# Moving twelve modulation tiles into the state-space stage of a hybrid decoder layer, with an earlier residual load and a longer activation ring

**Trace summary.** The page is one execution under the profiler, slowest core; times in us unless marked ns, Lnnn a source line. Parts: engine busy times, 40 slices in busy tenths (PEclk is TensorE's granted clock), DMA queues, the critical chain, the costliest instruction groups (busy, mean ns, idle before and its releaser), DMA issues.

```text
span 2567.5 us, 37404 instructions
## 1 busy us (share of the span) xinstructions
PE 2364.4 (92%) x14200; PEld 1994.6 (78%) x14200; DVE 1525.8 (59%) x2017; ACT 1074.4 (42%) x1341; POOL 182.0 (7%) x137
## 2 busy tenths in 40 slices
PE   6799997588779599999999988999999999999996
PEld 2499997456549598888888877888888888888885
DVE  0477765534457667777786766545555555555555
ACT  1366686211134333544555544444433333333333
POOL 0000000356400100000000121000000000000000
PEclk8899999789979899999999999999999999999998
DMA  9854546478777543666668788855766666666662
GB/s 387 360 180 180 180 164 213 140 287 308 278 287 255 182 161 132 203 203 203 217 217 290 259 311 303 275 185 187 255 235 236 230 225 240 233 241 230 243 230 98
DMA packets 150872, 593.48 MB, mean 231 GB/s; under 512 B 11852, under 2 KB 77780, under 8 KB 90872
## 3 DMA queue, kind: packets, MB, share of 16 engines
q1 hardware_dynamic: 141712, 540.98, 59.5%
q0 software_dynamic: 9072, 51.31, 5.5%
HBM read 546.44 MB, written 45.80 MB: 231 GB/s over the span
## 4 chain that ended last, share of the span: by engine, by line
PE 82%; DMA 8%; DVE 6%; issue 1%; ACT 1%; SPq 1%; POOL 0%; DVEq 0%; ACTq 0%; POOLq 0%
PE ps L538 78%; DVE sb L1408 4%; DMA sb<-in_w_ada 3%; DMA a_dram<-sb 3%; PE ps L575 3%; DVE sb L1411 1%; DVE sb L1414 1%; DMA sb<-rows_dram 0%; DMA sb<-in_xT 0%; SPq L450 0%; DVE sb L1421 0%; POOL sb L2166 0%; SPq L462 0%; PE ps L938 0%; PE ps L541 0%
## 5 line engine op out<-in xcount | busy, mean ns | idle before, releaser
L538 PE MATMUL ps<-sb,sb 128*128 128x512 f32 (+4 forms) x13002 | 2215.7, 332 | 134.5 <-DVE sb L1408 72.4
L538 PEld LDWEIGHTS ps<-sb,sb 128*128 128x128 f32 x13002 | 1943.3, 191 | 451.4 <-issue 111.8
L1408 DVE TENSOR_TENSOR sb<-sb,sb 128x2048 fp32r<-128x2048 f32 (+12 forms) x613 | 1032.8, 1703 | 440.8 <-ACT sb L1094 402.3
L1094 ACT CAST sb<-sb 128x2048 fp32r<-128x2048 f32 x340 | 648.3, 1907 | 509.8 <-PE ps L538 509.6
L1408 DVE TENSOR_TENSOR sb<-sb,ps 128x256 f32<-128x256 f32 (+3 forms) x193 | 93.7, 490 | 327.1 <-ACT sb L1328 132.8
L1328 ACT COPY sb<-ps 128x256 f32<-128x256 f32 x128 | 47.9, 374 | 383.4 <-PE ps L538 383.4
L575 PE MATMUL ps<-sb,sb 128*32 128x512 f32 x768 | 118.4, 705 | 28.6 <-DMA sb<-in_w_ada 20.0
L2166 POOL TENSOR_TENSOR sb<-sb,sb 128x1024 f32<-128x1024 f32 (+1 forms) x59 | 107.3, 1834 | 36.5 <-DVE sb L1644 12.7
L1414 DVE SCALAR_TENSOR_TENSOR sb<-sb,sb,sb 128x288 f32<-128x288 f32 (+3 forms) x192 | 86.8, 475 | 21.4 <-ACT sb L1272 3.6
L1320 ACT COPY sb<-ps 128x512 f32<-128x512 f32 x64 | 66.3, 1148 | 42.6 <-DMA g_dram<-sb 42.6
L575 PEld LDWEIGHTS ps<-sb,sb 128*32 128x32 f32 x768 | 19.1, 118 | 74.5 <-DMA sb<-in_w_ada 47.5
(11 more groups left out here) (168 smaller groups left out, 606.5 us busy)
## 6 DMA issues: line engine op xcount, KB each, us to landing
sb<-in_peer_u SPq DMA_DIRECT2D x128, 1024.0 KB, 5.1
sb<-in_peer_v SPq DMA_DIRECT2D x128, 1024.0 KB, 5.3
sb<-in_w_ada SPq DMA_DIRECT2D x96, 1024.0 KB, 7.7
sb<-in_w_in SPq DMA_DIRECT2D x52, 1024.0 KB, 4.8
sb<-in_w_out SPq DMA_DIRECT2D x16, 1024.0 KB, 5.6
sb<-in_w_q SPq DMA_DIRECT2D x16, 1024.0 KB, 4.8
a_dram<-sb SPq DMA_DIRECT2D x128, 128.0 KB, 5.2
g_dram<-sb SPq DMA_DIRECT2D x8, 2048.0 KB, 12.9
```

Of the source, the lines that this page charges most:

```text
L538: return pe.matmul(out, l, r, start=start, stop=stop)
L1094: act.copy(whi[:, slot % 2], wring[:, slot]).then_inc(sem("hi_ready"), 1)
L1408: return dve.tensor_tensor(out, x, y, op)
```

**Old kernel.**

| what | before |
|---|---|
| median of 3 runs | 2569.95 us (2561.11 to 2572.51) |
| profiled execution: time, span | 2569.21 us, 2567.5 us |
| TensorE busy (matmul) | 2364.4 us (92% of the span) |
| TensorE weight load, overlapping it | 1994.6 us (78%) |
| VectorE busy | 1525.8 us (59%) |
| ScalarE busy | 1074.4 us (42%) |
| GpSimd busy | 182.0 us (7%) |
| HBM traffic | 592.24 MB, 231 GB/s over the span |
| mean granted TensorE clock | 0.958 of full speed |

**Reference program.**

```python
mod = (jax.nn.silu(c) @ w_ada + b_ada)[:, None, :]
sh1, sc1, g1, sh2, sc2, g2 = jnp.split(mod, 6, axis=-1)
hm = rmsnorm(x, norm1_w) * (1 + sc1) + sh1
m, states = mixer(hm, ...)                 # w_in, conv, SSD scan + gated DeltaNet scan, norms, w_out
x = x + g1 * m
hf = rmsnorm(x, norm2_w) * (1 + sc2) + sh2
x = x + g2 * peer(hf, peer_w_q, peer_sub_keys, peer_u, peer_v)
```

**Modification.** The last 12 tiles of the modulation are taken out of the tail: three groups (`ada_ssd`) stand in the SSD stage, the loop works on the 48 tiles after them, and VectorE adds the first 12 results ahead of the loop. For the sample states the keys and queries are laid out in a zeroed tile of 64 blocks of 16 columns (32 before) by GpSimd ahead of the loop instead of by VectorE behind it; the sums leave TensorE in two halves of a bank and need two transposes instead of one. The residual `xT` is reloaded ahead of both halves of the sample states instead of between them. The ring `z` has four places instead of three, in the space of `qst`.

```diff
@@ -53,7 +53,7 @@
 T_GATE = T_CONV + N_CONV
 T_ADA2 = T_GATE + N_GATE
 T_OUT = T_ADA2 + N_ADA2
-T_REST = T_ADA2 + 48
+N_SSD = N_ADA2 - 48
 T_Q = T_OUT + N_OUT
 T_U = T_Q + N_Q
 
...
@@ -300,10 +301,10 @@
         gst = (gst0, gst1)
         left[0] = tmp_off + 5888
         qkp, vn, ksm, vsm = take(64), take(64), take(64), take(64)
-        vrow, skr, egk = take(128, parts=64), take(128), take(64)
+        vrow, skr, egk = take(128, parts=64), take(2, 128), take(64)
         assert left[0] <= tmp_off + 6700
         gsk = (view(br_off, 32, 128), view(xT_off, 32, 128))
-        kqz = view(br_off + 4096, 64, 32)
+        kqz = view(cv_off + TB * T, 64, 16)
         gvb = view(cv_off + TV * T, 16, 128)
 
 
...
@@ -360,6 +360,7 @@
         qst_off = left[0]
         qst = take(SLOTS, TP)
         assert left[0] <= xT_off
+        z = view(qst_off, SLOTS, TP)
         qTs = view(oh_off, 16, TS)
 
         ug = (view(sk_off, D), view(work_off, D))
@@ -433,10 +434,11 @@
             four(a["w_ada"], lo_ready, L_OUT, t0=N_FIRST)
             for half in (1, 0):
                 if half == 0:
+                    tiles(a["w_ada"], gemm_done, T_ADA2, N_SSD, t0=N_FIRST, first=1)
                     sp.wait_ge(sem("m_exp"), 3)
                 for h in range(4):
                     sp.dma_start(gsk[half][:, 8 * h:8 * h + 8, :], gdn_s_in[:, 4 * half + h]).then_inc(sem("ld_gsk"), 16)
-            tiles(a["w_ada"], gemm_done, T_ADA2, N_ADA2, t0=N_FIRST, first=1)
+            tiles(a["w_ada"], gemm_done, T_ADA2, N_ADA2, t0=N_FIRST, first=N_SSD // SLOTS)
             four(a["w_out"], gemm_done, T_OUT)
 
             sp.wait_ge(sem("gdn_free"), 5)
@@ -445,11 +447,10 @@
             for c in range(2):
                 sp.wait_ge(sem(f"sst_stored{c}"), 64)
             sp.wait_ge(sem("skq_ps"), 1)
+            sp.dma_start(xT, a["xT"]).then_inc(sem("ld_x"), 16)
             for half in range(2):
                 for h in range(4):
                     sp.dma_start(gst[half][:, 8 * h:8 * h + 8, :], gdn_s_in[:, 4 * half + h]).then_inc(sem(f"ld_gst{half}"), 16)
-                if half == 0:
-                    sp.dma_start(xT, a["xT"]).then_inc(sem("ld_x"), 16)
             tiles(a["w_out"], lo_ready, L_OUT, N_OUT, first=1)
             tiles(a["w_q"], lo_ready, L_Q, N_Q)
 
@@ -477,7 +478,7 @@
                 if u >= 3:
                     e = u - 3
                     sp.wait_ge(sem("gelu_done"), e + 1 + past("gelu_done"))
-                    sp.dma_start(a["a_dram"][e // 4, :, e % 4 * TP:(e % 4 + 1) * TP], z[:, e % 3, :]).then_inc(sem(f"act_stored{e % 3}"), 16)
+                    sp.dma_start(a["a_dram"][e // 4, :, e % 4 * TP:(e % 4 + 1) * TP], z[:, e % SLOTS, :]).then_inc(sem(f"act_stored{e % SLOTS}"), 16)
                 if u == S_ROWS + 5:
                     sp.wait_ge(sem("hs_ready"), 4)
                     sp.dma_start(a["hs_dram"], hs[0:TS]).then_inc(sem("hs_stored"), 16)
...
@@ -569,10 +570,10 @@
             pe.wait_ge(sem("cond_ready"), 1)
             pe.wait_ge(sem("ld_const"), 16)
 
-            def ada_part(s):
+            def ada_part(s, bank=6):
 
                 for j in range(4):
-                    last = pe.matmul(ps[32 * j:32 * j + 32, 6, :], sT[:, 4 * s + j, :],
+                    last = pe.matmul(ps[32 * j:32 * j + 32, bank, :], sT[:, 4 * s + j, :],
                                      wring[:, s, :, :].rearrange("p (k c) n -> p k (c n)", k=4)[:, j, :],
                                      start=s == 0, stop=s == SLOTS - 1, tile_position=(0, 32 * j))
                 last.then_inc(gemm_done, 1)
@@ -654,7 +655,17 @@
                     last = mm(ps[:, 6, (2 * c + g) * 128:(2 * c + g + 1) * 128], cv[:, TB + g, s], cv[:, TC + g, s])
             last.then_inc(sem("cb_ps"), 1)
 
+            def ada_ssd(g):
+                for s in range(SLOTS):
+                    pe.wait_ge(landed[s], 16 * (T_ADA2 // SLOTS + g + 1))
+                    ada_part(s, 6 if g else 4)
+
+            def turn_ssd(g):
+                ada_turn(N_FIRST // SLOTS + g + 1, (12 + g * SLOTS) * NC)
+
             pe.wait_ge(sem("bt_ready"), 1)
+            pe.wait_ge(sem("norm_sqrt"), 17)
+            ada_ssd(0)
             pe.wait_ge(sem("xw_ready"), 1)
             for g in range(2):
                 last = mm(ps[:, g, :], Bt[:, 0, g * 128:(g + 1) * 128],
@@ -671,10 +682,12 @@
 
             pe.wait_ge(sem("norm_sqrt"), 17)
             pe.wait_ge(sem("h1_ready"), 1)
+            turn_ssd(0)
             for c in range(2):
                 pe.wait_ge(sem("m_ready"), c + 1)
                 if c == 1:
                     pe.wait_ge(sem("y_evac"), 8)
+                    turn_ssd(1)
                 for h in range(HS):
                     hp, q = h // 2, h % 2
                     out = ps[64 * q:64 * q + 64, 4 + hp // 4, (hp % 4) * 128:(hp % 4 + 1) * 128]
@@ -685,11 +698,12 @@
                             last.then_inc(sem("y_ps"), 1)
                 if c == 1:
                     last.then_inc(sem("m_used"), 1)
+                ada_ssd(c + 1)
             pe.wait_ge(sem("ce_ready"), 1)
 
             for h in range(HS):
                 hp, q = h // 2, h % 2
-                out = ps[64 * q:64 * q + 64, 6 + hp // 4, (hp % 4) * 128:(hp % 4 + 1) * 128]
+                out = ps[64 * q:64 * q + 64, hp // 4, (hp % 4) * 128:(hp % 4 + 1) * 128]
                 last = pe.matmul(out, h1T[:, h * 64:(h + 1) * 64], Mb[:, h, :], start=True, stop=True,
                                  skip_group_check=True)
                 if h % 2:
@@ -704,11 +718,12 @@
             def ada(i, j):
 
                 s, n = j % SLOTS, j // SLOTS
-                pe.wait_ge(landed[s], i * 48 + (T_ADA2 // SLOTS * 16 + 16 * n + 16))
+                pe.wait_ge(landed[s], i * 48 + ((T_ADA2 + N_SSD) // SLOTS * 16 + 16 * n + 16))
                 if s == 0 and n:
-                    ada_turn(i * 3 + (N_FIRST // SLOTS + n), (n - 1) * (SLOTS * NC))
+                    ada_turn(i * 3 + ((N_FIRST + N_SSD) // SLOTS + n), (n - 1) * (SLOTS * NC))
                 ada_part(s)
 
+            turn_ssd(2)
             pe.wait_ge(sem("bcs_ready"), 1)
             pe.wait_ge(sem("y_evac"), 24)
             pe.wait_ge(sem("hso_ready"), 2)
@@ -761,7 +776,7 @@
                     last = mm(ps[:, 0, h * 128:(h + 1) * 128], Tt[:, 2 * h, :], Rv[:, 2 * h, :])
                 last.then_inc(sem("vn_ps"), 1)
                 ada(i, 11)
-                ada_turn(i * 3 + (N_FIRST // SLOTS + 3), 2 * SLOTS * NC)
+                ada_turn(i * 3 + ((N_FIRST + N_SSD) // SLOTS + 3), 2 * SLOTS * NC)
                 pe.wait_ge(sem("vn_ready"), i * 2 + 1)
                 for h in range(2):
                     last = mm(ps[:, 1, h * 128:(h + 1) * 128], kd[:, 2 * h, :], VN[:, 2 * h, :])
@@ -788,38 +803,29 @@
                 last.then_inc(sem("s_ps"), 1)
 
 
-            def ada_rest(g):
-                for s in range(SLOTS):
-                    pe.wait_ge(landed[s], 16 * (T_REST // SLOTS + g + 1))
-                    ada_part(s)
-                ada_turn((T_REST - T_ADA2 + N_FIRST) // SLOTS + g + 1, g * SLOTS * NC)
-
-            pe.wait_ge(sem("gdn_free"), 5)
             pe.wait_ge(sem("ld_gsk"), 128)
             pe.wait_ge(sem("kq_ready"), 1)
-            for j in range(16):
-                for r in range(4):
-                    state = 16 * r + j
-                    last = pe.matmul(ps[32 * r:32 * r + 32, 2, 0:128], kqz[:, state, :], gsk[state // 32][:, state % 32, :],
-                                     start=j == 0, stop=j == 15, tile_position=(0, 32 * r))
+            for half in range(2):
+                for j in range(8):
+                    for r in range(4):
+                        state = 32 * half + 8 * r + j
+                        last = pe.matmul(ps[32 * r:32 * r + 16, 2, half * P:(half + 1) * P], kqz[:, state, :],
+                                         gsk[half][:, state % 32, :], start=j == 0, stop=j == 7, tile_position=(0, 32 * r))
             last.then_inc(sem("skq_ps"), 1)
-            pe.wait_ge(sem("qkp_ready"), 1)
+            pe.wait_ge(sem("gdn_free"), 5)
             mm(ps[:, 1, 0:64], ones, qkp).then_inc(sem("qk_ps"), 1)
-            ada_rest(0)
-            pe.wait_ge(sem("skr_ready"), 1)
-            tr(ps[:, 2, 128:256], skr).then_inc(sem("skq_ps"), 1)
+            pe.wait_ge(sem("skr_ready"), 4)
+            for half in range(2):
+                last = tr(ps[:, 3, half * P:(half + 1) * P], skr[:, half, :])
+            last.then_inc(sem("skq_ps"), 1)
 
             norm(4)
             norm(4)
             pe.wait_ge(sem("vns_ready"), 1)
-            tr(ps[0:64, 3, 0:128], vn).then_inc(sem("vrow_ps"), 1)
-            ada_rest(1)
-
-            for half in range(2):
-                for h in range(4):
-                    norm(1)
-                if half:
-                    ada_rest(2)
+            tr(ps[0:64, 2, 0:128], vn).then_inc(sem("vrow_ps"), 1)
+
+            for h in range(HG):
+                norm(1)
 
 
```

(89 more changed lines are left out.)

**Outcome.** Faster: a run takes 1.1% less time than it did.

| | before | with the change |
|---|---|---|
| median | 2571.23 us (4 runs, 2561.11 to 2573.47) | 2537.59 us (4 runs, 2536.07 to 2541.98) |
| ratio | 1 | 0.9885, 95% interval 0.9863 to 0.9908 |
| profiled execution: time, span | 2569.21 us, 2567.5 us | 2537.25 us, 2535.7 us |
| mean granted TensorE clock | 0.958 | 0.965 |

The change is 33.6 us (1.3%) faster by the medians, 1.15% by the ratio. Timed a second time on another occasion it had 2540.26 us beside 2564.74 us, ratio 0.9900 (0.9881 to 0.9918). The HBM traffic is the same, 592.24 MB.

The account below looks back on a forecast made before the run. The prediction took the kernel as bound by TensorE, busy for 92% of the span. Its terms, 12 + 4.6 + 10 - 3 = 23.6 us, led from 2570 to 2546 us, with 2531 to 2563 us expected 8 times in 10.

Parts of the forecast that it names:

- The tail: Behind the DeltaNet loop, waits for zeroing, copies and modulation tiles go; VectorE's eight reciprocals then limit: 12 of some 15 us.
- The residual: Before the output projection, VectorE waited 12.79 us for its load and TensorE lost 4.62 us; loading earlier saves 4.6 us.
- The ring: In the expert stage, a fourth place gives one more tile of slack against late stores: 10 of some 15 us.
- The SSD stage and the loop: Three tile groups nearly fit TensorE's SSD-stage gaps; their turns, VectorE's new add and late weights lengthen that stage 3 us.
- The strongest rival: Eight tiles land late, SSD stage and loop grow 25 us, ring gives nothing: near 2583 us; slower overall given 0.07.

**Why the prediction was right, and which of its terms were off.**

The forecast was 2546 us, 23.6 us less than before, as the sum of 12 us in the tail, 4.6 us for the residual, 10 us for the ring and 3 us lost in the SSD stage. Measured were 2537.6 us, 33.6 us less than the kernel before, and 2540.3 us in the second timing, 24.5 us less. The mechanisms were those forecast. That the sum came so near is in part luck: in the traces the tail and the output projection gave 5.9 us more than forecast, the ring some 6 us instead of 10, and the stretch ahead of the SSD stage, for which nothing was forecast, was 2 to 7 us longer in every trace with the moved tiles than in the two without.

**The main cause** is that the last twelve modulation tiles left the tail, together with the layout of the state products' operands in blocks, which GpSimd now does ahead of the loop (the early blocks). In the traces the tail fell from 56.0 to 41.1 us and the output projection from 105.7 to 98.0 us, 22.5 us of the 31.8 us by which the two traces differ. Both figures repeat in the other traces of kernels with these parts to within 0.4 us, but for one trace in which TensorE's clock was low for part of the tail. A kernel with the moved tiles alone, without the ring, the early blocks and the new place of the residual, has a tail of 46.8 us and a projection of 98.5 us: the tiles, with blocks of 16 columns instead of 32, carry 9.2 and 7.2 us of the gain, and the early blocks 5.7 us more. That split is read from traces: by the medians the moved tiles alone gained 7.5 us (ratio 0.9975, 0.9954 to 0.9995) and the early blocks with the residual's new place 9.8 us more.

**The tail (12 us forecast, 14.9 measured).** The forecast took VectorE's eight reciprocals of the heads as the floor and cut 15 us to 12. The cut was the mistake: the reciprocals were already back to back before the change, one every 2.24 us, and all the work ahead of them moved. The first and the third reciprocal of the tail (the third is the first of the heads) before:

```profile
720.01 1.80 DVE L1421 RECIPROCAL sb<-sb 128x264 f32<-128x264 f32 x1 [0.56 <-ACT sb L1057]
...
730.99 1.80 DVE L1421 RECIPROCAL sb<-sb 128x264 f32<-128x264 f32 x1 [3.98 <-ACT sb L1057]
```

and the third after:

```profile
721.88 1.80 DVE L1428 RECIPROCAL sb<-sb 128x264 f32<-128x264 f32 x1 [0.15 <-DVE sb L1421]
```

The first comes 8.65 us after the loop's last product (714.73 - 706.08) instead of 19.75 (720.01 - 700.26). From it to the first of the heads it is 7.15 us instead of 10.98, since ScalarE no longer waits 5.08 us for tiles between the two kinds of norm. The two are the whole 14.9 us: from the first of the heads to the projection it is 25.29 us in both.

**The residual (4.6 us forecast, 7.6 measured).** That TensorE's stop of 4.62 us would go was right, and its price was too low. Before, TensorE ran at a mean granted clock of 0.77 at the projection's start (12.56 us for 80 products) and again at 0.71 behind the stop (57 products in 9.55 us), so partly at the lower of its two levels, 1.2 GHz, twice; after, 0.74 over the first 9.83 us and 1.00 from then on. At the pace of the undisturbed stretch (96.29 us for 768 products, 0.125 us each) the 57 products are 7.1 us, so the second slow start cost 2.4 us beside the stop. The windows of these products before (columns: from and to, us, busy us and instructions of TensorE, its weight load, VectorE, ScalarE and GpSimd, granted clock, DMA share, GB/s):

```profile
756.28:768.84 12.56, 12.56 (x80) 12.34 (x80) 2.04 (x2) 3.80 (x7) 0.00 (x0) 0.77 1.12 352
773.45:783.00 9.55, 9.55 (x57) 9.55 (x58) 7.90 (x16) 3.08 (x5) 0.00 (x0) 0.71 1.08 384
```

and after:

```profile
747.17:757.00 9.83, 9.83 (x62) 9.83 (x63) 4.79 (x5) 3.29 (x6) 0.00 (x0) 0.74 0.58 215
757.00:767.00 10.00, 10.00 (x85) 10.00 (x83) 7.41 (x13) 4.77 (x10) 0.00 (x0) 1.00 0.29 107
```

The order of the loads, though, did nothing once the tiles were gone. With the residual put back between the two halves of the sample states it was issued at 721.96 us, landed 20 us before the projection began, and the projection took 98.25 us. What was late before was the queue: it stood behind the last modulation tiles and the output tiles after them, and reached the sample states at 747.84 us and the residual at 759.39 us:

```profile
747.84 11.51 SPq L450 DMA_DIRECT2D sb<-in_state_gdn  x4
759.39 1.74 SPq L452 DMA_DIRECT2D sb<-in_xT  x1
```

Moving the tiles freed it. Whether the new order alone would have helped the kernel before, where it would have put the residual 11.5 us earlier, no run shows.

**The ring (10 us forecast, 14.0 in the trace of the change).** The count of 10 us lies at the upper end of what the runs give. With the ring of four alone VectorE's 80.7 us of waits for activation stores went to zero, the expert stage fell by 6.9 us, and the kernel by about 5.5 us (ratio 0.9972, 0.9950 to 0.9994). Timed side by side, the change with four places and with three differed by 10.7 us in the medians. In the four traces with four places the stage took 287.6, 294.7, 295.5 and 295.9 us, in the four with three places 297.8 to 301.6 us. The 14.0 us are the best of the first set against the worst of the second, and the place itself is worth some 6 us in the traces (the means are 293.4 and 299.3 us). The Trainium skill says under "Perfetto Trace Analysis", section "Optimization Strategy", that the same gap repeating for a stretch on the engine that should be saturated can mean too few buffers for the next tile. This trace agrees as to the cause, with 21 waits that all ended with one more buffer; but they were VectorE's, and TensorE's own idle time in the stage fell only from 15.2 to 9.4 us with the ring alone. Where the rest of that stage's time goes now is shown too: to stores of the gate table, two waits of 17 to 23 us in the chain of each trace with four places, behind which ScalarE stands (between the same two points its waits for them are 24.0 us in the best trace and 29.7 to 33.9 us in the seven others). Why those stores landed earlier in the best execution is not known.

**The SSD stage and the loop (3 us lost by forecast).** The SSD stage lost nothing: 42.47 us before, 42.36 after, with 12.2 us more TensorE work in it. The gaps were wide enough, the loads landed in time, and the granted clock over the stage rose from 0.66 to 0.81, so the last products took 1.97 us instead of 3.68. The loop lost 1.7 us in the first trace and 3.2 to 6.3 us in the others, but the kernel with the ring alone, whose loop is the one of before, was 2.6 us longer there too, so some of it is the difference from one execution to the next. In the first trace TensorE waited 3.3 us for modulation tiles (2.6 before) and 3.5 us for GpSimd, a wait that it did not have before and that the moved tiles alone show as well (3.3 us).

**What stays open.** All six traces with the moved tiles reach the SSD stage at 456.2 to 459.2 us, the two without at 452.0 and 454.0, although the work ahead of it is the same. Between 60 and 115 us, where the first modulation tiles stream in, the loads ran at 392 GB/s in the latter and 352 to 380 in the former, and the granted clock was 0.81 and 0.84 in the latter and 0.72 to 0.81 in the former. No run isolates this, so whether it belongs to the change or to the executions that were traced is not known. It may be part of why the moved tiles alone gained 7.5 us by the medians, where the tail and the projection gained 16.4 us in its trace.

The strongest rival, late weights that lengthen the SSD stage and the loop by 25 us, did not happen: the stage moved a mean of 269 GB/s where it had moved 65, and its length stayed.

**What to carry to other kernels.**

Work that waits for nothing but its weights belongs where its engine idles behind others; here it also freed the load queue behind it, and a load that comes late is to be looked for in what its queue waits for before its order among its neighbours is changed. A short stop of TensorE costs more than its length when the granted clock is low behind it (4.62 us of stop, 2.4 us of slower products). A ring of store buffers is to be checked against the longest landing in the stage where the DMA engines are busiest and not the median alone (here 12.9 us against 6.5 before); and once it is long enough, the gain ends at the next store in line.

**What the runs showed of the hardware.**

Stores of 128 KB from one queue landed after 4.9 us at least, 5.9 to 6.5 us in the median and 12.8 to 13.6 us at most within one stage (DMA share 0.79 to 0.84) (five traces). Two executions of one program differed by 7.9 us in that stage (287.6 and 295.5 us), with waits for the gate table's stores of 17.0 and 21.0 us in one and 21.7 and 22.6 us in the other. The 128 small state products took 3.69 us when they followed the loop's last products directly (granted clock 1.00), and 5.35, 5.10 and 6.21 us behind idle times of 4.23, 4.92 and 5.33 us (0.67, 0.71 and 0.58); the two kernels with 3.69 and 5.35 us have the same block width (16 columns; the other two 32), so that the difference is the clock's and not the blocks'.
